# Hyena's inverse transform in paired frequencies, and a later place for its readers

## The chip, the cores and the metric

One core of a Trainium2 chip runs the whole program. The metric is the time of one execution on the device, in microseconds. Before the change it is 2467.48 us, the median of three runs (2467.28 to 2470.25).

## The reference, cut to what matters

A two-layer backbone: an even layer (attention beside a gated short convolution), an odd layer (Hyena), each followed by an MLP. The change lies in the odd layer's long convolution, which is computed by a transform of twice the length:

```python
def bidir_long_conv(u, filt, skip):
    b, n, ch = u.shape                                   # n = 256, ch = 2048
    k2 = jnp.concatenate([filt[:, :ch], filt[::-1, ch:]], axis=0)
    uf = jnp.fft.rfft(u.astype(jnp.float32), n=2 * n, axis=1)
    kf = jnp.fft.rfft(k2, n=2 * n, axis=0)
    y = jnp.fft.irfft(uf * kf[None], n=2 * n, axis=1)[:, :n]
    return (y + u.astype(jnp.float32) * skip.astype(jnp.float32)).astype(u.dtype)

def hyena_mixer(h, w_in, conv_w, conv_b, filt, skip):
    p = depthwise_conv(h @ w_in, conv_w) + conv_b
    x0, x1, v = jnp.split(p, 3, axis=-1)
    return x0 * bidir_long_conv(x1 * v, filt, skip)
```

## The kernel before

All large products are cut into **units** of 512 output columns. A unit u streams 2048 x 512 weights in four quarters kg = 0 to 3 of 1 MB each. Each quarter passes through a fixed chain: SyncE issues its DMA into `w_raw` (slot kg, L414), ScalarE copies it to `w_hi` (`hi`, L1401), VectorE makes the remainder `w_lo` (`lo`, L884), TensorE multiplies with both (`gemm`, L521: per quarter 32 matmuls of 256 columns on w_hi and 16 on w_lo). `w_hi` and `w_lo` have two slots, so a quarter is made while the one two before it is in use. The accumulators of a unit are the four banks `acc`; the next unit starts in a bank once VectorE has copied it away (`fetch`, L924, semaphore psum_free).

VectorE's order in a unit is fixed by `body(u, ...)`: tiles, lo(u,2), `mid`, tiles, lo(u,3), tiles, lo(u+1,0), tiles, `fetched` (the copies), lo(u+1,1), `post`. The "tiles" are pieces of the modulation vectors' product: 0.5 MB tiles of `mod_rest` that SyncE loads into two slots of `m_raw` (L403) and VectorE multiplies and sums (L892, semaphore m_steps). The eight tiles of a Hyena group are spread 2, 3, 3 over its three units. SyncE's queue is in order: `unit` issues the four quarters' DMAs, each behind a wait for lo_done of the unit before, and behind the third and the fourth quarter's the unit's own tiles; a tile's DMA waits until VectorE has finished the tile two before it.

The odd layer has four groups j of 512 channels, three units each (x1, v and x0, from unit U_D = 45 on), then the output product (U_ODOUT). The first group is written out, the other three are a loop. In a group: `x1_in`, `v_in` and `x0_in` are short convolutions on VectorE in the `post` place of each unit (12 to 16 operations of 256 elements). TensorE transposes u in the third unit (`turn`) and behind it does the forward transform into the four `aux` banks. `product(j)` on VectorE multiplies with the filter's spectrum, from `kf` and, loaded into `uT` once the forward transform has read it, from the second half of k_freq. `inverse(j-1)` runs on TensorE in the next group's first unit, behind quarter 1: 16 fp32 matmuls, each recorded as two passes, of 256 columns, into aux[0] and aux[1]. `convolved(j-1)` on VectorE reads them in the `mid` place of the same unit (adds the skip, gates with x0, makes the high and low parts with ScalarE's `y_high` between). For the last group both are in the first unit of the output product, which needs the result at its quarter 3.

Of the kernel before, what the change touches and what calls it, by code (L numbers as in the profile page):

```python
# [29 lines left out]
ds = bass.ds  # L30
# [126 lines left out]
def bass_dit_kernel(nc, x_in, ctx_in, vec_in, tab_in, fwd_in, rope_in, inv_in, small_in, fw3_in, decay_in,  # L157
                    mod_first, mod_rest, ffn_w1, ffn_w2, ev_w_in, ev_w_out, od_w_in, od_w_out, out):
    stack = ExitStack()
    with stack:  # L160
# [50 lines left out]
        fwd_first = early_b[:, 12:14, :]  # L211
        sq_early = early_b[:, 14:16, :].rearrange("p k (h t) -> p (k h) t", h=2)
        fwd = scr[:, 1024:2048].rearrange("p (t f) -> p t f", t=2)
        inv = late[:, :].rearrange("p (r t) -> p r t", r=4)
        rope = late

        fh = late[0:FHID, 0:2 * T].rearrange("p (i t) -> p i t", i=2)
# [289 lines left out]

        @block.tensor
        def _(pe):
            def gemm(u, rhs, ready=None, with_ctx=False, mid=None, first=False, opening=False, closing=False, banks=acc):  # L510


                def product(part, kg, ft, kc, a):
                    k = 4 * kg + kc
                    w = (w_hi if part == "hi" else w_lo)[:, kg % 2, kc * 512 + ft * P:kc * 512 + ft * P + P]
                    start, stop = k == 0 and part == "hi" and a == 0, k == 15 and part == "lo"
                    if with_ctx:
                        mm = pe.matmul(aux[ft][:, 0:T], w, act_b[:, k, a:a + T], start=start, stop=stop)  # L518
                        if stop:
                            mm.then_inc(ctx_full, 1)  # L520
                    return pe.matmul(banks[ft][:, 0:T], w, rhs[:, k, a:a + T], start=start, stop=stop)  # L521

                def bank(ft):
                    if not first:
                        pe.wait_ge(psum_free, u * 4 + (ft - 3))

                for kg in range(4):
                    pe.wait_ge(hi_done, u * 4 + (kg + 1))
                    if ready is not None and not opening:
                        s, base, per = ready  # L530
                        pe.wait_ge(s, base + per * 4 * (kg + 1))
                    if closing and kg == 3:
                        for ft in range(4):
                            for kc in range(4):
                                for a in (0, T):
                                    mm = product("hi", kg, ft, kc, a)
                            if ft == 3:
                                mm.then_inc(hi_used, 1)
                            if ft == 0:
                                pe.wait_ge(lo_done, u * 4 + 4)  # L540
                            for kc in range(4):
                                mm = product("lo", kg, ft, kc, 0)
                            mm.then_inc(psum_full, 1)
                        continue
                    if opening:
                        s, base, per = ready
                        for kc in range(4):
                            pe.wait_ge(s, base + 4 * kg + kc + 1)
                            for ft in range(4):
                                if kg == 0 and kc == 0:  # L550
                                    bank(ft)
                                for a in (0, T):
                                    mm = product("hi", kg, ft, kc, a)
                    else:
                        for ft in range(4):
                            if kg == 0:
                                bank(ft)
                            for kc in range(4):
                                for a in (0, T):
                                    mm = product("hi", kg, ft, kc, a)  # L560
                    mm.then_inc(hi_used, 1)
                    pe.wait_ge(lo_done, u * 4 + (kg + 1))
                    for ft in range(4):
                        for kc in range(4):
                            mm = product("lo", kg, ft, kc, 0)
                        if kg == 3:
                            mm.then_inc(psum_full, 1)
                    if kg < 3:
                        mm.then_inc(ws_free, 1)
                    if kg == 1 and mid:  # L570
                        mid()

            def gemm_wide(u, rhs, ready, banks, opening=False):

# [249 lines left out]
            def inverse(j):  # L824

                pe.wait_ge(yf_ready, j * 2 + 2)
                for ct in range(4):
                    for r in range(4):
                        mm = pe.matmul(aux[ct // 2][:, ct % 2 * T:ct % 2 * T + T], yf[:, r, ct * P:ct * P + P],  # L829
                                       inv[:, r, :], start=(r == 0), stop=(r == 3))  # L830
                    mm.then_inc(y_full, 1)

            def turn(j):
# [8 lines left out]
            def hyena(j, first=False):  # L842
                for n in range(3):
                    gemm(j * 3 + (U_D + n), act_a, (normed, 48, 1),
                         mid=(None if first else (lambda: inverse(j - 1)), None, lambda: turn(j))[n],
                         opening=first and n == 0)
                pe.wait_ge(ut_ready, j * 2 + 2)
                for r in range(4):
# [23 lines left out]
        def _(dve):  # L872
# [436 lines left out]
            next_input(3, 48, 1, 96, "mix_g", U_D)  # L1309


            def od_conv(dst, col, j):

                conv(dst, None, lambda k: j * 4 + (VEC["od_conv"][0] + 48 * k + col), j * 4 + (VEC["od_conv_b"][0] + col))
# [17 lines left out]
                load_sums(j * 3 + (U_D + 2))  # L1332
                od_conv(lambda ft: x0_blk[:, ft, :], 0, j)

            def product(j):

                dve.wait_ge(u_full, j * 4 + 4)
                flat = worked[:, :, :].rearrange("p f t -> p (f t)")
                for hf in range(2):
                    dve.wait_ge(k_landed[hf], j * 16 + 16)  # L1340
                    kr, ki = ((kf, uT)[hf][:, i, :] for i in range(2))
                    t0, t1 = flat[:, 0:512], flat[:, 512:1024]
                    own.done(TT(yf[:, hf, :], aux[hf][:, :], kr, ALU.mult))
                    if hf:
                        dve.wait_ge(yf_ready, j * 2 + 1)
                    a = own.done(TT(t0, aux[2 + hf][:, :], ki, ALU.mult))
                    own.done(TT(yf[:, 2 + hf, :], aux[hf][:, :], ki, ALU.mult))
                    b = own.done(TT(t1, aux[2 + hf][:, :], kr, ALU.mult))
                    own.wait(a)
                    own.done(TT(yf[:, hf, :], yf[:, hf, :], t0, ALU.subtract))  # L1350
                    own.wait(b)
                    TT(yf[:, 2 + hf, :], yf[:, 2 + hf, :], t1, ALU.add).then_inc(yf_ready, 1)

            def convolved(j):

                for ct in range(4):
                    dve.wait_ge(y_full, j * 4 + (ct // 2 * 2 + 2))
                    mark = own.done(STT(out=center(ct), in0=u_blk[:, ct, :], scalar=vec[:, ds(j * 4 + (VEC["skip"][0] + ct), 1)],
                                        in1=aux[ct // 2][:, ct % 2 * T:ct % 2 * T + T], op0=ALU.mult, op1=ALU.add))
                for ct in range(4):  # L1360
                    own.wait(mark - 3 + ct)
                    TT(worked[:, ct, :], center(ct), x0_blk[:, ct, :], ALU.mult).then_inc(b_val, 1)
                low(lambda ft: ds(j * 4 + ft, 1), j * 4 + 80)

            def hyena(j, first=False):
                for n, post in enumerate((x1_in, v_in, x0_in)):
                    body(j * 3 + (U_D + n), lambda: sums(j * 3 + (U_D + n)), lambda: post(j),
                         j + MU_D, share(n, 3, 1), slots=NARROW,
                         mid=None if n or first else (lambda: convolved(j - 1)))
                product(j)  # L1370

            hyena(0, True)
            with own.loop(3, 50, 1) as j:
                hyena(j)
            clear_squares(119)
            gate = 96 + 32
            body(U_ODOUT, lambda: residual(U_ODOUT, 0, gate), lambda: x_squares(20, 120), mid=lambda: convolved(3))
# [19 lines left out]
        def _(act):  # L1397
# [195 lines left out]
            head_high(N_Q - 2)  # L1593
            copy_turned(2 * N_Q - 1)
            head_high(N_Q - 1)
            act.dma_start(late[:, :], inv_in).then_inc(inv_landed, 16)
            act.dma_start(scr[:, 1024:2048], fwd_in).then_inc(inv_landed, 16)

            for j in range(2):
# [32 lines left out]

            def hyena(j, first=False):
                for n in range(3):
                    body(j * 3 + (U_D + n), mid=None if n or first else (lambda: y_high(j - 1)),
                         late_mid=(lambda: turned(j)) if n == 2 else None)
                act.dma_start(kf[:, :, :], k_dram[ds(j, 1), :, 0:4:2, :].rearrange("o p r c -> (o p) r c"))\
                    .then_inc(k_landed[0], 16)
# [22 lines left out]
def constants():  # L1661
# [7 lines left out]
    tau = np.arange(T)  # L1669
    theta = np.pi * (2 * np.arange(T) + 1) / NF  # L1670
    c, s = np.cos(np.outer(tau, theta)), np.sin(np.outer(tau, theta))
    fwd = np.concatenate([c, -s], axis=1).reshape(2, P, 2 * T).transpose(1, 0, 2)
    inv = (np.concatenate([c.T, -s.T], axis=0) / T).reshape(4, P, T).transpose(1, 0, 2)
    pick = np.tile(np.eye(32, 2), (4, 1))
    tab = np.concatenate([np.eye(P), np.ones((P, P)), pick], axis=1).astype(f4)
    axis = HEAD_DIM // 2
# [7 lines left out]
    for a, pos in enumerate((row, col)):  # L1684
# [6 lines left out]
            perm[other + np.arange(q), lo + np.arange(q)] = 1  # L1691
    back = np.zeros(T, f4)
    back[1:] = -t_norm[:-1]
    return feats.T.copy(), -t_norm, back, tab, fwd.reshape(P, -1).astype(f4), inv.reshape(P, 4 * T).astype(f4), \
        np.concatenate([cos, sin, perm], axis=1).astype(f4)


# [51 lines left out]
```

## Time and profile before

| | us |
|---|---|
| median of three runs | 2467.48 |
| the profiled execution | 2467.65 |
| its span | 2465.9 |
| TensorE busy | 2372.1 |
| VectorE busy | 1823.9 |
| ScalarE busy | 1015.1 |
| records of the inverse (L829), each | 0.38, 128 of them |

"Busy" counts an instruction from its start to its end, and TensorE's overlap each other; the distance from one start to the next is what a matmul costs. The times below are microseconds from the span's start. Groups are numbered by j, 0 to 3; groups 1 to 3 are the loop. Group 2 runs from 1454.5 to 1540.4.

### The profile page before, as it was taken

The numbers are of one execution on the slowest core, as the hardware profiler recorded it, in microseconds if no ns is written. First come the engines' busy times: TensorE is split into PE (matmuls) and PEld (weight loads), VectorE is DVE, ScalarE is ACT, GpSimd is POOL, SyncE is SP. The second block draws the span as 40 slices with busy tenths as digits, with TensorE's granted clock in tenths as the row PEclk, the third lists the DMA queues.
The fourth block names the chain that finished last, engine by engine and source line by source line (L and its number), as shares of the span: only waits on it lengthen the run. The fifth ranks groups of instructions, "written<-read, shape, count | busy, mean of one in ns | idle before, by whom it ended". The sixth has DMA issues, their size and how long they took to land.

```text
span 2465.9 us, 37957 instructions
## 1 busy us (share of the span) xinstructions
PE 2372.1 (96%) x14656; PEld 2073.9 (84%) x14656; DVE 1823.9 (74%) x2439; ACT 1015.1 (41%) x963; POOL 0.2 (0%) x4
## 2 busy tenths in 40 slices
PE   6899799998999999999989999999899999999997
PEld 2369478997888888888889989999788888888887
DVE  3557769988888888888888777875878655665565
ACT  4432334434444444444443223233444444444444
POOL 0000000000000000000000000000000000000000
PEclk7789899998999999999999999999999999999999
DMA  9897178996888888888875566556677555555552
GB/s 355 279 327 284 51 267 326 344 339 242 303 292 312 321 299 302 298 320 316 294 260 183 208 225 220 197 196 211 216 283 267 185 190 203 187 178 194 193 189 102
DMA packets 266042, 613.82 MB, mean 249 GB/s; under 512 B 12208, under 2 KB 12336, under 8 KB 265456
## 3 DMA queue, kind: packets, MB, share of 16 engines
q1 hardware_dynamic: 260992, 602.08, 68.6%
q10 hardware_dynamic: 4912, 9.77, 1.1%
q8 instruction: 103, 1.69, 0.3%
q14 instruction: 35, 0.29, 0.0%
HBM read 605.51 MB, written 6.29 MB: 248 GB/s over the span
## 4 chain that ended last, share of the span: by engine, by line
PE 86%; DVE 6%; DMA 3%; ACT 2%; issue 1%; SPq 0%; DVEq 0%; ACTq 0%
PE acc L578 20%; PE aux L578 20%; PE acc L521 17%; PE acc L604 11%; PE aux L604 10%; PE aux L521 2%; PE aux L656 1%; DMA w_raw<-mod_first 1%; ACT w_hi L1401 1%; PE aux L829 1%; PE aux L850 1%; DMA w_raw<-od_w_in 1%; DMA scr<-k_freq 1%; PE aux L518 1%; DVE w_lo L884 1%
## 5 line engine op out<-in xcount | busy, mean ns | idle before, releaser
L884 DVE TENSOR_TENSOR w_lo<-w_raw,w_hi 128x2048 fp32r<-128x2048 f32 x372 | 849.6, 2290 | 260.1 <-ACT w_hi L1401 244.8
L1401 ACT ACTIVATE w_hi<-w_raw 128x2048 fp32r<-128x2048 f32 x372 | 710.1, 1912 | 625.1 <-PE acc L521 278.1
L578 PE MATMUL acc<-act_a,w_hi 128*128 128x512 f32 x1216 | 295.4, 396 | 6.7 <-issue 4.5
L578 PE MATMUL aux<-act_a,w_hi 128*128 128x512 f32 x1216 | 290.1, 391 | 0.0
L578 PEld LDWEIGHTS acc<-act_a,w_hi 128*128 128x128 f32 x1216 | 226.9, 191 | 53.5 <-issue 5.8
L521 PE MATMUL acc<-act_a,w_hi 128*128 128x256 f32 x1920 | 261.7, 287 | 6.1 <-DVE summed L924 3.6
L578 PEld LDWEIGHTS aux<-act_a,w_hi 128*128 128x128 f32 x1216 | 223.4, 188 | 43.3
L521 PEld LDWEIGHTS acc<-act_a,w_hi 128*128 128x128 f32 x1920 | 247.6, 194 | 9.4 <-issue 4.5
L578 PE MATMUL acc<-act_b,w_hi 128*128 128x512 f32 x1024 | 244.3, 391 | 0.0
L892 DVE SCALAR_TENSOR_TENSOR m_raw<-m_raw,wide 128x1024 f32<-128x1024 f32 x180 | 217.7, 1218 | 5.0 <-DMA m_raw<-mod_rest 4.7
L578 PEld LDWEIGHTS acc<-act_b,w_hi 128*128 128x128 f32 x1024 | 188.2, 188 | 36.4
L578 PE MATMUL aux<-act_b,w_hi 128*128 128x512 f32 x896 | 213.7, 391 | 0.0
L578 PEld LDWEIGHTS aux<-act_b,w_hi 128*128 128x128 f32 x896 | 164.7, 188 | 31.8
L892 DVE SCALAR_TENSOR_TENSOR scr<-scr,wide 128x1024 f32<-128x1024 f32 x140 | 169.2, 1219 | 0.0
L604 PEld LDWEIGHTS acc<-act_a,w_lo 128*128 128x128 f32 x1216 | 155.9, 191 | 5.9
L604 PEld LDWEIGHTS aux<-act_a,w_lo 128*128 128x128 f32 x1216 | 155.9, 191 | 5.9
L604 PE MATMUL aux<-act_a,w_lo 128*128 128x256 f32 x1216 | 157.7, 283 | 0.0
L604 PE MATMUL acc<-act_a,w_lo 128*128 128x256 f32 x1216 | 157.7, 283 | 0.0
L604 PEld LDWEIGHTS acc<-act_b,w_lo 128*128 128x128 f32 x1024 | 131.3, 191 | 5.0
L604 PE MATMUL acc<-act_b,w_lo 128*128 128x256 f32 x1024 | 132.8, 283 | 0.0
L521 PE MATMUL acc<-act_a,w_lo 128*128 128x256 f32 x960 | 132.1, 283 | 0.0
L521 PE MATMUL acc<-act_b,w_hi 128*128 128x256 f32 x1024 | 129.7, 284 | 0.0
(169 smaller groups left out, 2189.2 us busy)
## 6 DMA issues: line engine op xcount, KB each, us to landing
w_raw<-ffn_w SPq DMA_DIRECT2D x256, 1024.0 KB, 7.0
m_raw<-mod_rest SPq DMA_DIRECT2D x180, 512.0 KB, 6.4
scr<-mod_rest SPq DMA_DIRECT2D x140, 512.0 KB, 6.7
w_raw<-od_w_in SPq DMA_DIRECT2D x48, 1024.0 KB, 8.1
w_raw<-ev_w_in SPq DMA_DIRECT2D x36, 1024.0 KB, 9.2
w_raw<-mod_first SPq DMA_DIRECT2D x32, 1024.0 KB, 9.6
w_raw<-ev_w_out SPq DMA_DIRECT2D x16, 1024.0 KB, 10.0
w_raw<-od_w_out SPq DMA_DIRECT2D x16, 1024.0 KB, 5.1
```

Of the source, the lines that this page charges most:

```text
L518: mm = pe.matmul(aux[ft][:, 0:T], w, act_b[:, k, a:a + T], start=start, stop=stop)
L521: return pe.matmul(banks[ft][:, 0:T], w, rhs[:, k, a:a + T], start=start, stop=stop)
L578: return pe.matmul(banks[:, ft, :], w_hi[:, kg % 2, kc * 512 + ft * P:kc * 512 + ft * P + P], rhs[:, k, :], start=(k == 0), stop=False)
L604: mm = pe.matmul(banks[:, ft, 0:T], w_lo[:, kg % 2, kc * 512 + ft * P:kc * 512 + ft * P + P], rhs[:, k, 0:T], start=False, stop=(k == 15))
L656: mm = pe.matmul(aux[r][:, :], fwd_first[:, tt, r * P:r * P + P], (f_sum if r < 2 else f_dif)[:, tt, :], start=(tt == 0), stop=(tt == 1))
L829: mm = pe.matmul(aux[ct // 2][:, ct % 2 * T:ct % 2 * T + T], yf[:, r, ct * P:ct * P + P], inv[:, r, :], start=(r == 0), stop=(r == 3))
L850: mm = pe.matmul(aux[r][:, :], fwd[:, tt, r * P:r * P + P], uT[:, tt, :], start=(tt == 0), stop=(tt == 1))
L884: TT(w_lo[:, kg % 2, :], w_raw[:, kg, :], w_hi[:, kg % 2, :].bitcast(F32), ALU.subtract)\
L892: STT(out=raw, in0=raw, scalar=1.0, in1=wide[:, i % 2 * 1024:i % 2 * 1024 + 1024], op0=ALU.mult, op1=ALU.mult, accum_out=m_part[:, i:i + 1 ...
L1401: return act.activation(out_, in_, func, **kw)
```

## The change

- **Transform matrices.** The upper half of the frequencies is put in reverse order, so that row i of one half and row i of the other are a pair whose cosines and sines agree up to a sign that depends on the parity of the position. The inverse then needs only 128 columns for the even positions (from the pairs' sums) and 128 for the odd ones (from the differences). Its matrices take 512 columns of `late` instead of 1024.
- **Product.** It is split: `low_half(j)` stays where `product` was; `high_half(j)` computes the other half and then sums and differences of the two halves, ten operations of 512 in place of six. It stands in the `mid` place of the next group's first unit; for the last group it directly follows the loop.
- **Inverse.** Still 16 matmuls, of 128 columns. In the looped groups it moves from behind quarter 1 to behind quarter 2 of the first unit. For the last group it stays.
- **Readers.** `convolved` writes its sum to `worked` with positions put back in order (a step of two elements). In the looped groups it moves from `mid` of the first unit to ahead of `x1_in` in its `post` place; ScalarE's `y_high` moves behind hi(u+1,1). For the last group both stay.

```diff
-        inv = late[:, :].rearrange("p (r t) -> p r t", r=4)
+        inv = late[:, 0:512].rearrange("p (r t) -> p r t", r=4)
@@ gemm
                     if kg == 1 and mid:
                         mid()
+                    if kg == 2 and late_mid:
+                        late_mid()
@@ inverse
                 pe.wait_ge(yf_ready, j * 2 + 2)
                 for ct in range(4):
-                    for r in range(4):
-                        mm = pe.matmul(aux[ct // 2][:, ct % 2 * T:ct % 2 * T + T], yf[:, r, ct * P:ct * P + P],
-                                       inv[:, r, :], start=(r == 0), stop=(r == 3))
+                    for odd in range(2):
+                        a = ct % 2 * T + odd * P
+                        for r in (odd, odd + 2):
+                            mm = pe.matmul(aux[ct // 2][:, a:a + P], yf[:, r, ct * P:ct * P + P], inv[:, r, :],
+                                           start=(r < 2), stop=(r >= 2))
                     mm.then_inc(y_full, 1)
@@ hyena, TensorE
-                         mid=(None if first else (lambda: inverse(j - 1)), None, lambda: turn(j))[n],
+                         mid=(lambda: turn(j)) if n == 2 else None,
+                         late_mid=None if n or first else (lambda: inverse(j - 1)),
@@ VectorE
-            def product(j):
+            def times(j, hf):
+
+                dve.wait_ge(k_landed[hf], j * 16 + 16)
+                kr, ki = ((kf, uT)[hf][:, i, :] for i in range(2))
+                a = own.done(TT(yf[:, hf, :], aux[hf][:, :], kr, ALU.mult))
+                own.done(TT(flat[:, 0:512], aux[2 + hf][:, :], ki, ALU.mult))
+                own.done(TT(yf[:, 2 + hf, :], aux[hf][:, :], ki, ALU.mult))
+                own.done(TT(flat[:, 512:1024], aux[2 + hf][:, :], kr, ALU.mult))
+                return a
+
+            def low_half(j):
                 dve.wait_ge(u_full, j * 4 + 4)
+                a = times(j, 0)
+                own.wait(a + 1)
+                own.done(TT(yf[:, 0, :], yf[:, 0, :], flat[:, 0:512], ALU.subtract))
+                own.wait(a + 3)
+                own.done(TT(yf[:, 2, :], yf[:, 2, :], flat[:, 512:1024], ALU.add))
+
+            def high_half(j):
+
+                own.wait(own.last())
+                a = times(j, 1)
+                for i, op in ((0, ALU.subtract), (1, ALU.add)):
+                    t = flat[:, 512 * i:512 * i + 512]
+                    own.wait(a + 1 + 2 * i)
+                    own.wait(own.done(TT(t, yf[:, 2 * i + 1, :], t, op)))
+                    own.wait(own.done(TT(yf[:, 2 * i + 1, :], yf[:, 2 * i, :], t, ALU.subtract)))
+                    TT(yf[:, 2 * i, :], yf[:, 2 * i, :], t, ALU.add).then_inc(yf_ready, 1)
@@ convolved
-                    mark = own.done(STT(out=center(ct), in0=u_blk[:, ct, :], scalar=vec[:, ds(j * 4 + (VEC["skip"][0] + ct), 1)],
-                                        in1=aux[ct // 2][:, ct % 2 * T:ct % 2 * T + T], op0=ALU.mult, op1=ALU.add))
+                    by_parity = [ap.rearrange("p (s odd) -> p odd s", odd=2) for ap in (worked[:, ct, :], u_blk[:, ct, :])]
+                    y = aux[ct // 2][:, ct % 2 * T:ct % 2 * T + T].rearrange("p (odd s) -> p odd s", odd=2)
+                    mark = own.done(STT(out=by_parity[0], in0=by_parity[1],
+                                        scalar=vec[:, ds(j * 4 + (VEC["skip"][0] + ct), 1)], in1=y,
+                                        op0=ALU.mult, op1=ALU.add))
@@ hyena, VectorE
+                def after(n):
+                    if n == 0 and not first:
+                        convolved(j - 1)
+                    (x1_in, v_in, x0_in)[n](j)
+
+                for n in range(3):
+                    body(j * 3 + (U_D + n), lambda: sums(j * 3 + (U_D + n)), lambda: after(n),
                          j + MU_D, share(n, 3, 1), slots=NARROW,
-                         mid=None if n or first else (lambda: convolved(j - 1)))
-                product(j)
+                         mid=None if n or first else (lambda: high_half(j - 1)))
+                low_half(j)
@@ hyena, ScalarE
-                    body(j * 3 + (U_D + n), mid=None if n or first else (lambda: y_high(j - 1)),
+                    body(j * 3 + (U_D + n), None if n or first else (lambda: y_high(j - 1)),
                          late_mid=(lambda: turned(j)) if n == 2 else None)
```

## Rows read from the trace of the kernel before

**Rows 1.** The page, section 1: busy us, share of the span, instructions of each engine.
```profile
PE 2372.1 (96%) x14656; PEld 2073.9 (84%) x14656; DVE 1823.9 (74%) x2439; ACT 1015.1 (41%) x963; POOL 0.2 (0%) x4
```

**Rows 2.** Busy time by stretches, group 2: PE, PEld, DVE, ACT, POOL, PEclk, DMA share, GB/s.
```profile
1456.00:1542.00 86.00, 84.34 (x635) 79.28 (x634) 66.86 (x107) 25.29 (x18) 0.00 (x0) 1.00 0.59 208
```

**Rows 3.** Who waited for whom, 1340 to 1660: us in total, times, longest us.
```profile
PE acc L521 <- DVE summed L924: 2.7, 3, 1.1
```

**Rows 4.** Timeline, group 2, first unit: start us, length us, engine, line, operation, count.
```profile
1454.50 4.39 PE L521 MATMUL acc<-act_a,w_hi 128*128 128x256 f32 x32
...
1459.01 0.69 DVE L1343 TENSOR_TENSOR scr<-aux,scr 128x512 f32<-128x512 f32 x1
...
1462.01 0.69 DVE L1352 TENSOR_TENSOR scr<-scr,worked 128x512 f32<-128x512 f32 x1
1463.40 0.69 DVE L1343 TENSOR_TENSOR scr<-aux,scr 128x512 f32<-128x512 f32 x1 [0.70 <-DMA scr<-k_freq]
...
1464.49 2.08 PE L521 MATMUL acc<-act_a,w_lo 128*128 128x256 f32 x16
...
1467.14 7.17 PE L829 MATMUL aux<-late,scr 128*128 128x256 f32 x32 [0.57 <-DVE scr L1352]
...
1473.97 4.18 PE L521 MATMUL acc<-act_a,w_hi 128*128 128x256 f32 x32
```

**Rows 5.** Timeline, TensorE, early: 128 columns at half clock; one column at full clock.
```profile
6.55 6.26 PE L637 MATMUL aux<-tab,silu 128*128 128x128 f32 x32 [0.19 <-DVE silu L1056]
...
248.97 1.16 PE L736 MATMUL aux<-tab,scr 128*128 128x1 f32 x9 [1.31 <-ACT scr L1401]
```

**Rows 6.** Timeline, VectorE, attention: the second waits for the first.
```profile
270.79 0.68 DVE L1169 TENSOR_TENSOR scr<-scr,late 128x512 f32<-128x512 f32 x1
271.50 0.69 DVE L1170 TENSOR_TENSOR scr<-scr,worked 128x512 f32<-128x512 f32 x1
```

**Rows 7.** Timeline, group 2: the end of convolved and what follows it.
```profile
1474.47 0.87 DVE L1358 SCALAR_TENSOR_TENSOR summed<-scr,vec,aux 128x256 f32<-128x256 f32 x2 [2.58 <-PE aux L829]
...
1477.94 1.22 DVE L892 SCALAR_TENSOR_TENSOR m_raw<-m_raw,wide 128x1024 f32<-128x1024 f32 x1
```

**Rows 8.** Timeline, group 2: second unit, up to the third's start.
```profile
1485.66 4.00 PE L521 MATMUL acc<-act_a,w_hi 128*128 128x256 f32 x32
...
1492.86 2.29 DVE L884 TENSOR_TENSOR w_lo<-w_raw,w_hi 128x2048 fp32r<-128x2048 f32 x1
1495.07 1.22 DVE L892 SCALAR_TENSOR_TENSOR m_raw<-m_raw,wide 128x1024 f32<-128x1024 f32 x1
...
1497.11 1.73 SPq L414 DMA_DIRECT2D w_raw<-od_w_in  x3
...
1504.08 1.91 ACT L1401 ACTIVATE w_hi<-w_raw 128x2048 fp32r<-128x2048 f32 x1 [6.70 <-DMA w_raw<-od_w_in]
...
1509.95 2.29 PE L521 MATMUL acc<-act_a,w_hi 128*128 128x256 f32 x17 [1.08 <-DVE summed L924]
```

**Rows 9.** Timeline, the last group's product and inverse.
```profile
1635.60 0.69 DVE L1352 TENSOR_TENSOR scr<-scr,worked 128x512 f32<-128x512 f32 x1
...
1636.25 2.08 PE L521 MATMUL acc<-act_b,w_lo 128*128 128x256 f32 x16
...
1638.17 7.07 PE L829 MATMUL aux<-late,scr 128*128 128x256 f32 x32
```

**Rows 10.** Busy time by stretches behind TensorE's stop at 552.3; PEclk follows POOL.
```profile
552.30:554.30 2.00, 0.02 (x1) 0.00 (x0) 1.91 (x6) 1.19 (x4) 0.00 (x0) 1.00 1.07 416
554.30:562.80 8.50, 2.23 (x6) 1.42 (x6) 3.80 (x16) 5.09 (x8) 0.00 (x0) 0.50 0.60 229
```

**Rows 11.** Timeline, TensorE, the start of Hyena's first unit.
```profile
1288.97 6.74 PE L521 MATMUL acc<-act_a,w_hi 128*128 128x256 f32 x32 [2.38 <-DVE act_a L1040]
1295.55 2.08 PE L521 MATMUL acc<-act_a,w_lo 128*128 128x256 f32 x16
```

More of the change, by code:

```diff
@@ L509, in _, with gemm @@
         def _(pe):
-            def gemm(u, rhs, ready=None, with_ctx=False, mid=None, first=False, opening=False, closing=False, banks=acc):
+            def gemm(u, rhs, ready=None, with_ctx=False, mid=None, late_mid=None, first=False, opening=False, closing=False, banks=acc):
                 def product(part, kg, ft, kc, a):
@@ L1309, in _ @@
             next_input(3, 48, 1, 96, "mix_g", U_D)
+            flat = worked[:, :, :].rearrange("p f t -> p (f t)")
             def od_conv(dst, col, j):
@@ L1333, in x0_in @@
                 od_conv(lambda ft: x0_blk[:, ft, :], 0, j)
-            def product(j):
-                dve.wait_ge(u_full, j * 4 + 4)
[L1338 to L1352, printed above, removed]
+            def times(j, hf):
[6 more added lines that the diff above has]
+                return a
@@ L1354, in convolved @@
             def convolved(j):
+                own.wait(own.last())
                 for ct in range(4):
                     dve.wait_ge(y_full, j * 4 + (ct // 2 * 2 + 2))
-                    mark = own.done(STT(out=center(ct), in0=u_blk[:, ct, :], scalar=vec[:, ds(j * 4 + (VEC["skip"][0] + ct), 1)],
-                                        in1=aux[ct // 2][:, ct % 2 * T:ct % 2 * T + T], op0=ALU.mult, op1=ALU.add))
+                    by_parity = [ap.rearrange("p (s odd) -> p odd s", odd=2) for ap in (worked[:, ct, :], u_blk[:, ct, :])]
[3 more added lines that the diff above has]
+                                        op0=ALU.mult, op1=ALU.add))
@@ L1360, in convolved @@
                 for ct in range(4):
                     own.wait(mark - 3 + ct)
-                    TT(worked[:, ct, :], center(ct), x0_blk[:, ct, :], ALU.mult).then_inc(b_val, 1)
+                    TT(worked[:, ct, :], worked[:, ct, :], x0_blk[:, ct, :], ALU.mult).then_inc(b_val, 1)
                 low(lambda ft: ds(j * 4 + ft, 1), j * 4 + 80)
             def hyena(j, first=False):
-                for n, post in enumerate((x1_in, v_in, x0_in)):
-                    body(j * 3 + (U_D + n), lambda: sums(j * 3 + (U_D + n)), lambda: post(j),
+                def after(n):
+                    if n == 0 and not first:
+                        convolved(j - 1)
+                    (x1_in, v_in, x0_in)[n](j)
@@ L1368, in hyena @@
+                for n in range(3):
+                    body(j * 3 + (U_D + n), lambda: sums(j * 3 + (U_D + n)), lambda: after(n),
                          j + MU_D, share(n, 3, 1), slots=NARROW,
-                         mid=None if n or first else (lambda: convolved(j - 1)))
-                product(j)
+                         mid=None if n or first else (lambda: high_half(j - 1)))
+                low_half(j)
             hyena(0, True)
-            with own.loop(3, 50, 1) as j:
+            with own.loop(3, 54, 1) as j:
@@ L1374, in _ @@
                 hyena(j)
+            high_half(3)
             clear_squares(119)
@@ L1595, in _ @@
             head_high(N_Q - 1)
-            act.dma_start(late[:, :], inv_in).then_inc(inv_landed, 16)
+            act.dma_start(late[:, 0:512], inv_in).then_inc(inv_landed, 16)
             act.dma_start(scr[:, 1024:2048], fwd_in).then_inc(inv_landed, 16)
@@ L1671, in constants @@
     c, s = np.cos(np.outer(tau, theta)), np.sin(np.outer(tau, theta))
-    fwd = np.concatenate([c, -s], axis=1).reshape(2, P, 2 * T).transpose(1, 0, 2)
-    inv = (np.concatenate([c.T, -s.T], axis=0) / T).reshape(4, P, T).transpose(1, 0, 2)
+    back_c, back_s = c[:, :P - 1:-1], s[:, :P - 1:-1]
+    fwd = np.concatenate([c[:, :P], back_c, -s[:, :P], back_s], axis=1).reshape(2, P, 2 * T).transpose(1, 0, 2)
+    inv = (np.stack([c[0::2, :P], c[1::2, :P], -s[0::2, :P], -s[1::2, :P]]) / T).transpose(2, 0, 1)
     pick = np.tile(np.eye(32, 2), (4, 1))
@@ L1693, in constants @@
     back[1:] = -t_norm[:-1]
-    return feats.T.copy(), -t_norm, back, tab, fwd.reshape(P, -1).astype(f4), inv.reshape(P, 4 * T).astype(f4), \
+    return feats.T.copy(), -t_norm, back, tab, fwd.reshape(P, -1).astype(f4), inv.reshape(P, 2 * T).astype(f4), \
         np.concatenate([cos, sin, perm], axis=1).astype(f4)
```

## The prediction

> **What bounds the kernel now.** I read the page first: TensorE is busy 96% of the span, VectorE 74% [rows 1]. Then the busy time by stretches: in one of the Hyena groups that the change touches (86 us each), TensorE is busy 84.3 us at full clock, VectorE 66.9 and ScalarE 25.3, and the DMA share is 0.59 [rows 2]. So TensorE sets the pace, and only what shortens TensorE's own stream, or keeps it from waiting, can gain. The list of waits shows what TensorE waits for there: three times, 2.7 us together, for the copies that free its banks [rows 3]. The timeline of group 2 shows the other wait: the 16 w_lo matmuls from 1464.49 take 1.92 us (as those of the last group do, 1636.25 to 1638.17), so TensorE could go on at 1466.41, but the inverse starts at 1467.14, 0.73 us late, behind the product [rows 4, 9]. In the other two looped groups (inverses at 1381.77 and 1553.00) that is 0.51 and 0.68 us; the last inverse, at 1638.17, does not wait [rows 9].
>
> I write S0, S1, S2 for the moments at which TensorE starts a group's first, second and third unit: 1454.50, 1485.66 and 1509.95 in group 2 [rows 4, 8].
>
> **The inverse.** Before: 32 records of 256 columns, from 1467.14 to 1473.97, 6.83 us or 0.213 each [rows 4]. After: again 32 records (16 fp32 matmuls in two passes), of 128 columns. Streaming alone halves to 0.107. What may not halve is the weight load, one per record. Bounds: records of a single column start 0.11 us apart ((1.16 - 0.25)/8, 0.25 being a record's own length in that group) [rows 5]; records of 128 columns at half clock 0.19 to 0.21 apart, so streaming-bound there [rows 5]. The nearest row is the w_lo stream: 256 columns in one pass, also 0.107 us of streaming with a load of 128 columns for each, and it takes 1.92/16 = 0.120 [rows 9]; a quarter of a unit, 48 such matmuls, is 5.76 us. I take 0.120: 3.84 us, 2.99 less for each of four inverses, 12.0 in all (3.3 each at 0.11).
>
> The Trainium skill's page "TensorE: Matmul & The Clock Gate", section "Back-to-back issue gap", gives about 81 ns for each pair of load and matmul at 128 columns. By that figure, an estimate, the inverse would take 2.6 us and the whole sum be 5 us smaller; no row here has fp32 records that close together.
>
> **The product, split.** VectorE now does the low half (6 operations of 512) ahead of lo(u,2) and the high half (10) behind it. Independent operations start 0.60 us apart (five steps from 1459.01 to 1462.01) [rows 4]; one that waits for the one before it starts 0.71 after it [rows 6]. Low half: from S0+4.51, 3.6 us, to S0+8.1. lo(u,2) takes 2.2 (start to next start: 1492.86 to 1495.07) [rows 8], to S0+10.3. The second half of k_freq is there at S0+8.9 [rows 4], so it delays nothing. High half: 4 x 0.60 + 4 x 0.71 + 0.60 + 0.69 = 6.5, so it ends at S0+16.8. TensorE, having done three quarters of the unit instead of two, asks for it at S0 + 11.91 + 5.76 = S0+17.67. The wait of 0.73 goes, with a margin of 0.8 us. lo(u,3) moves from behind convolved to about S0+18, TensorE wants it at S0+25: covered. The four added operations lie beside TensorE's work.
>
> **The readers of the inverse, moved.** convolved (4 + 4 + 4 operations) goes from the middle of the first unit to behind lo(u+1,1), ahead of x1_in. Its price without waits: its second pair starts at 1474.47 and the next work at 1477.94, 3.47 us, and the first pair is 0.8 more: 4.3 us [rows 7]. Its reads and writes with a step of two floats are not in the trace; bounds are nothing and the same again for the four scalar_tensor_tensor (4 x 0.4 = 1.6 us). I take nothing, since the count of elements is the same.
>
> Who stands behind it? The timeline of the second unit is the heart of the argument [rows 8]. VectorE: x1_in, then lo(u+1,2) at 1492.86, then a modulation tile at 1495.07. SyncE may issue the unit's last modulation tile, and behind it in its queue the weights of the third unit, only once this tile's m_steps has come: 1497.11, though their buffer was long free. They land; ScalarE splits them at 1504.08; then lo(u+2,0), one more tile, the copies, and TensorE starts at 1509.95. From lo(u+1,2) to TensorE this chain is 17.1 us (16.5 in group 1, 17.1 in group 3), all in series. TensorE itself needs only 23.04 us for the unit (4 x 5.76), but the chain takes 24.29 from S1 (23.74 in group 1), and that is the bank wait of rows 3. So the second unit already hangs on VectorE's chain, and convolved is now put into it: S1 to S2 becomes 24.3 + 4.3 = 28.6 (28.0 in group 1). y_high on ScalarE, now behind hi(u+1,1), delays hi(u+1,2) from S1+4.0 to about S1+6.2 and is covered (TensorE wants it at S1+11.5).
>
> S1 moves ahead by 2.99 and the lost wait: 3.50, 3.72, 3.67 us in groups 1 to 3. So S2 moves by +0.8, +0.6, +0.6: **+2.0 us** for the three. What the inverse gains is handed over to a stop of TensorE before the third unit of 5.0, 5.5 and 5.5 us in place of 0.5, 1.1 and 1.1. From S2 to the next S0 nothing changes.
>
> **The last inverse.** It stays in its place, and the whole product, now 16 operations, is ahead of it. Before, the last operation starts at 1635.60 and the inverse at 1638.17, 1.9 us after its end at 1636.3 [rows 9]. After: 4 more operations (2.4) and 5 waits of 0.11 end it at about 1639.3: the inverse starts 1.15 late and is 2.9 to 3.0 shorter: **-1.8 us**. The units behind it are TensorE's own, so this one stays.
>
> **The clock.** A stop of 5 us is longer than any in this stage. When TensorE stopped at 552.3, its granted clock was still 1.00 up to 554.3 and 0.50 afterwards: it fell some 2 us into a stop [rows 10]. The skill's same page, section "Part 1: The HAM clock gate", has the engine throttled when idle and released by activity; the trace agrees. After the stop ahead of Hyena the first 32 matmuls of 256 columns take 6.58 us (1288.97 to 1295.55) instead of 32 x 0.120 = 3.84 [rows 11], 2.7 more. At half clock a stream that needs 0.120 needs 0.213, so 5 us of half clock cost 2.2. Bounds: 0, as the present stops of 1 us cost, and 2.7. I take 2.2 for each of three stops: **+6.6 us**.
>
> **The sum.** 2.0 - 1.8 + 6.6 = +6.8 us on the profiled execution's 2467.65 (span 2465.9 and 1.75 around it), which is 0.17 above the median of 2467.48: 2474.3 in the terms of the median. The half-megabyte of constants that becomes a quarter lands during attention with nobody waiting: nothing.
>
> **Rivals.**
> - The clock holds, or falls and rises inside the stops. For it: stops of 1 us don't lower it. Against: rows 10. Then +0.2: 2467.7 (2466.3 to 2469). Chance 0.15.
> - The chain does not carry convolved, because the weights of the third unit get issued earlier than I read. The inverse gains 12.0 and three waits of 1.9 together, less 1.15 in the last: 2454.7. Against: the order of SyncE's queue in all three groups. Chance 0.13. It is also the case of a change that does what its halved columns promise.
> - The strided operands cost what one more pass would: 1.6 us in each looped convolved, all of it in the chain, and longer stops: 2479. Place: between lo(u+1,1) and x1_in. It decides from any surcharge on, as that stretch has no slack. Chance 0.10.
> - The forecast, 0.62, with its own range 2470.5 to 2477.
>
> **How the numbers follow.** The likeliest case gives 2474.3. The range takes in the held clock and most of the strided case, and leaves out the kept gain: 2466.5 to 2479. A measurement of this kernel can tell about 0.2%, 4.9 us, from no change. Slower by more: 0.53 of the forecast's 0.62 (the rest lies under +4.9) and the strided case, 0.63. Within: 0.09 + 0.15 = 0.24. Faster: 0.13.
>
> **What would show it.** Inverse: 32 records in about 3.8 us, no wait on the product in groups 1 to 3, 1.1 us in the last. Third unit: TensorE idle before it for 5 us behind "summed" copies, with lo(u+1,2) at S1+11.5. Weights of the third unit issued 0.3 us after a modulation tile. Granted clock 0.5 for some us after each S2. Wrong if S1 to S2 stays near 24 us, if the inverse still takes over 5 us, or if the clock stays at 1.00.

## The result, and the profile after

| | before | after |
|---|---|---|
| median of 22 runs each, us | 2468.93 | 2473.15 |
| lowest to highest | 2463.25 to 2471.46 | 2464.99 to 2480.75 |
| profiled execution's span | 2465.9 | 2473.5 |
| one inverse, from its first record to the start of the matmul behind it | 6.83 | 3.49 |

The ratio of the two is 1.0017, with a 95% interval of 1.0009 to 1.0024: 4.2 us slower, by 2.2 to 5.9. It is a loss that can just be told from nothing, and less than the 0.2% (4.9 us) that the forecast took as the least it could tell.

TensorE's busy share is 95% now, in the page's first section, against 96% in [rows 1]. It is busy for 13.3 us less, but 7.3 of these lie before 300 us, where the change does not reach (252.3 us busy before, 245.0 after), so the share alone proves nothing:

```profile
PE 2358.8 (95%) x14656; PEld 2070.1 (84%) x14656; DVE 1835.0 (74%) x2455; ACT 1015.4 (41%) x963; POOL 0.2 (0%) x4
```

The first unit of group 2, in the timeline of after (start, length, engine, line, operation; L1346 to L1369 are the product, L833 the inverse), corresponds to [rows 4]:

```profile
1460.06 4.39 PE L521 MATMUL acc<-act_a,w_hi 128*128 128x256 f32 x32
...
1462.03 0.68 DVE L1346 TENSOR_TENSOR scr<-aux,scr 128x512 f32<-128x512 f32 x1
...
1468.81 0.69 DVE L1346 TENSOR_TENSOR scr<-aux,scr 128x512 f32<-128x512 f32 x1
...
1474.71 0.69 DVE L1369 TENSOR_TENSOR scr<-scr,worked 128x512 f32<-128x512 f32 x1
...
1475.81 2.08 PE L521 MATMUL acc<-act_a,w_lo 128*128 128x256 f32 x16
...
1477.73 3.73 PE L833 MATMUL aux<-late,scr 128*128 128x128 f32 x32
1481.22 4.08 PE L521 MATMUL acc<-act_a,w_hi 128*128 128x256 f32 x32
```

The reader sees three things. The inverse starts at S0+17.67, the moment quarter 2 is done (1475.81 + 1.92), without a wait. The product's high half has ended 2.3 us earlier. And the 32 records take 3.49 us, 0.109 each; half of the 0.213 of 256 columns, which is what streaming alone would leave, is 0.107.

The second unit of the same group, which corresponds to [rows 8]:

```profile
1487.05 4.00 PE L521 MATMUL acc<-act_a,w_hi 128*128 128x256 f32 x32
1487.59 2.28 DVE L889 TENSOR_TENSOR w_lo<-w_raw,w_hi 128x2048 fp32r<-128x2048 f32 x1
1489.79 1.65 DVE L1378 SCALAR_TENSOR_TENSOR worked<-scr,vec,aux 128x256 f32<-128x256 f32 x4
...
1494.04 1.38 DVE L1227 TENSOR_SCALAR scr<-summed,vec 128x256 f32<-128x256 f32 x4
...
1498.51 2.28 DVE L889 TENSOR_TENSOR w_lo<-w_raw,w_hi 128x2048 fp32r<-128x2048 f32 x1
...
1502.75 1.92 SPq L414 DMA_DIRECT2D w_raw<-od_w_in  x3
...
1508.17 2.08 PE L521 MATMUL acc<-act_a,w_lo 128*128 128x256 f32 x16
1509.17 1.91 ACT L1428 ACTIVATE w_hi<-w_raw 128x2048 fp32r<-128x2048 f32 x1 [10.40 <-DMA w_raw<-od_w_in]
...
1515.04 6.79 PE L521 MATMUL acc<-act_a,w_hi 128*128 128x256 f32 x32 [4.78 <-DVE summed L929]
1521.67 2.08 PE L521 MATMUL acc<-act_a,w_lo 128*128 128x256 f32 x16
```

convolved stands from 1489.79 to 1494.04, 4.25 us, and everything behind it is later. lo(u+1,2) is at S1+11.46. The third unit's weights are issued at S1+15.7, when TensorE has a third of the unit left. S2 is at S1+27.99. TensorE is done at 1510.09 and starts again at 1515.04. The list of waits for the stretch 1340 to 1665 sums this up: us in total, times, longest. It corresponds to [rows 3], which had 2.7 us:

```profile
PE acc L521 <- DVE summed L929: 18.1, 4, 6.0
```

Of the four, three are the stops of 4.9, 4.8 and 6.0 us; the fourth, 2.45 us, is the one of group 0 (the kernel before had 0.88 us there, just ahead of the stretch of [rows 3]). Busy time by stretches around the stop at 1510 (the number behind POOL's is the granted clock):

```profile
1508.00:1514.30 6.30, 2.25 (x19) 2.05 (x18) 3.09 (x2) 3.82 (x2) 0.00 (x0) 1.00 1.06 397
1514.40:1521.00 6.60, 5.96 (x28) 5.97 (x29) 6.60 (x16) 0.00 (x0) 0.00 (x0) 0.50 0.73 261
1521.20:1530.00 8.80, 8.80 (x75) 8.80 (x75) 6.48 (x12) 3.84 (x3) 0.00 (x0) 1.00 0.17 54
```

The clock falls to half (1.2 GHz) towards the end of the stop, and TensorE works at half speed for the next 6 us; its first 32 matmuls take 6.63 us from start to next start. The same happens behind the other two stops.

Where the 7.6 us between the two profiled spans are, from the starts of the units:

| stretch | before | after | difference |
|---|---|---|---|
| group 0 (same code in both up to the product at its end) | 80.38 | 83.37 | +2.99 |
| group 1, S0 to next S0 | 85.15 | 87.72 | +2.57 |
| group 2 | 85.91 | 88.14 | +2.23 |
| group 3 | 85.85 | 89.09 | +3.24 |
| first unit of the output product | 30.32 | 26.99 | -3.33 |

Group 0's difference is put down to chance: its code did not change, but its own stop before the third unit was 2.45 us in this execution (0.88 before) and the clock fell there too. Another execution of the kernel after, below, has a stop of 1.71 us there, no fall, and a group 0 that is 0.85 us longer than before. Without group 0 the profile says +4.7, the medians say +4.2.

### The profile page after: what moved, and what is told of

Its sections match the earlier page's. It is cut to its first block, busy times and chain, and to the rows that moved or that the text cites. A ratio compares the mean times of both kernels' runs of the same rounds, so it can differ in the third digit from the quotient of the medians.

```text
span 2473.5 us, 37990 instructions
## 1 busy us (share of the span) xinstructions
PE 2358.8 (95%) x14656; PEld 2070.1 (84%) x14656; DVE 1835.0 (74%) x2455; ACT 1015.4 (41%) x963; POOL 0.2 (0%) x4
## 4 chain that ended last, share of the span: by engine, by line
PE 86%; DVE 7%; DMA 3%; ACT 2%; issue 2%; DVEq 0%; SPq 0%; ACTq 0%
PE acc L580 20%; PE aux L580 19%; PE acc L521 17%; PE acc L606 11%; PE aux L606 10%; PE aux L521 2%; PE aux L658 1%; DMA w_raw<-mod_first 1%; DMA w_raw<-od_w_in 1%; PE aux L855 1%; PE aux L518 1%; ACT w_hi L1428 1%; DVE summed L1040 1%; DVE w_lo L889 1%; DVE act_a L1045 1%
## 5 line engine op out<-in xcount | busy, mean ns | idle before, releaser
L521 PE MATMUL acc<-act_a,w_hi 128*128 128x256 f32 x1920 | 269.0, 292 | 21.6 <-DVE summed L929 18.1
L521 PEld LDWEIGHTS acc<-act_a,w_hi 128*128 128x128 f32 x1920 | 254.9, 200 | 24.9 <-DVE summed L929 16.3
L580 PEld LDWEIGHTS acc<-act_a,w_hi 128*128 128x128 f32 x1216 | 227.2, 191 | 53.2 <-issue 5.8
```

The lines of the kernel that those rows point to most:

```text
L580: return pe.matmul(banks[:, ft, :], w_hi[:, kg % 2, kc * 512 + ft * P:kc * 512 + ft * P + P], rhs[:, k, :], start=(k == 0), stop=False)
```

## The experiments

The theory: the readers of the inverse were put on a chain that decides when the third unit starts, VectorE's order and behind it SyncE's queue; the stop that this makes costs by its length and by the clock. The rivals: the added work of the product, wherever it stands; a move that is hidden; a clock that costs nothing.

Every ratio below is to the kernel before, measured again beside the experiment. The ratio with its interval is one estimate and the difference of the medians is another; they differ by up to 2.6 us here, and both are given where that matters.

**The move alone**, on the kernel before:

```diff
 # body's mid of the first unit, VectorE
-mid=None if n or first else (lambda: convolved(j - 1))
 # post of the first unit, VectorE; it writes to worked, as summed holds the new unit's sums
+def after(n):
+    if n == 0 and not first:
+        convolved(j - 1)
+    (x1_in, v_in, x0_in)[n](j)
 # ScalarE: y_high(j - 1) from mid to behind hi(u+1,1)
```

> The kernel before, with one part of the change: convolved(j-1) stands ahead of x1_in and ScalarE's y_high behind hi(u+1,1); the inverse and the product are as before. My theory (the second unit hangs on VectorE's chain lo(u+1,2), tile, SyncE's queue, weights of the third unit): the stop of TensorE before each third unit grows from 0.5 to 1.1 us by 4.3 to 4.8 to 5.4 us in the three looped groups, and the granted clock falls behind each, another 2.4 us. So 3 x 4.3 + 3 x 2.4 = +20 us on the kernel before, about 2489. The rival theory (the lost gain is the price of the split product and its ten more dependent operations): the moved readers are hidden, within 2 us of the kernel before.

Measured: 2487.84 us against 2467.79, ratio 1.0073 (1.0054 to 1.0091): +20 us by the medians, the forecast number, and +18 (13 to 22) by the ratio. Timeline of its group 2, second unit: convolved, lo(u+1,2), the weights' issue, and TensorE's start.

```profile
1500.41 1.65 DVE L1359 SCALAR_TENSOR_TENSOR worked<-scr,vec,aux 128x256 f32<-128x256 f32 x4
...
1509.12 2.29 DVE L884 TENSOR_TENSOR w_lo<-w_raw,w_hi 128x2048 fp32r<-128x2048 f32 x1
...
1513.36 1.78 SPq L414 DMA_DIRECT2D w_raw<-od_w_in  x3
...
1525.72 2.50 PE L521 MATMUL acc<-act_a,w_hi 128*128 128x256 f32 x10 [4.85 <-DVE summed L924]
```

Here no product is split and no inverse is shorter, and the stops are 5.5, 4.9 and 5.4 us, with the clock falling behind each. The move is the cause of the stops. (These four readers write to consecutive elements and take 1.65 us, the same as the ones with a step of two in the kernel after: this step costs nothing.)

**The readers elsewhere**, on the kernel after:

```diff
 # VectorE, body, first unit of groups 1 to 3
                 mod_tiles(part[3], slots)
+                if gap:
+                    gap()          # convolved(j - 1), no longer in post
                 fetched()
 # ScalarE: y_high(j - 1) between hi(u+1,0) and hi(u+1,1)
```

> The kernel after, but convolved(j-1) stands ahead of the copies of the same unit (behind lo(u+1,0) and the tile), where VectorE sits idle for 3.5 us waiting for TensorE, and y_high between hi(u+1,0) and hi(u+1,1). The same operations in the same number. My theory: 3.5 of its 4.3 us are hidden there, so S1 to S2 is about 25 us, the stop before the third unit 1 to 2 us, and the clock stays at 1.00. That gives back 3 x 3.5 + 3 x 2.4 = 18 us: about 2455, 14 us below the kernel before. The rival (more work on VectorE, wherever it stands): within 3 us of the kernel after, 2473.

Measured: 2458.74 us, 0.9968 of the kernel before (0.9953 to 0.9984), 8 to 9 us below it and 12 to 14 below the kernel after. The clock stays at 1.00 in the three groups. It is not the full 18 us, and the timeline of its group 2 shows why (end of the first unit, then the start of the third):

```profile
1474.29 1.65 DVE L1380 SCALAR_TENSOR_TENSOR worked<-scr,vec,aux 128x256 f32<-128x256 f32 x4
...
1478.55 1.41 DVE L931 COPY summed<-acc 128x256 f32<-128x256 f32 x4
1479.02 4.10 PE L521 MATMUL acc<-act_a,w_hi 128*128 128x256 f32 x32 [1.35 <-DVE summed L931]
...
1503.01 2.18 PE L521 MATMUL acc<-act_a,w_hi 128*128 128x256 f32 x16 [0.70 <-DVE summed L931]
```

The readers don't fit into the hole entirely: the copies come 1.35 us late (0.9 in group 3, none in group 1), and 1.5, 0.7 and 1.3 us of stop are left before the third units. The last inverse waits 1.5 us, too. Same number of operations, 12 to 14 us less: the place, not the work, was the loss.

**SyncE's queue**, on the kernel after; VectorE, ScalarE and TensorE unchanged:

```diff
 def hyena(j, before, old=NARROW):                      # SyncE
+    t = mods(j + (MU_D - 1), EIGHT)
+    own = (t[0:2], t[2:4], t[5:8])
+    earlier = (before, t[0:2], t[0:4] + t[4:5])         # tile 4 behind the third unit's first weights
     for n, col in enumerate((1, 2, 0)):
         unit(j * 3 + (U_D - 3 + n), od_w_in, 0, j * 512 + (col * D_MODEL - 512),
-             mods(j + (MU_D - 1), share(n, 3, 1)),
-             mods(j + (MU_D - 1), share(n - 1, 3, 1)) if n else before, slots=NARROW, old=None if n else old)
+             own[n], earlier[n], slots=NARROW, old=None if n else old)
```

> The kernel after, with SyncE's queue changed in one place: the second unit's last modulation tile is issued behind the third unit's first weights instead of ahead of them. VectorE's order is untouched. My theory (the weights wait in SyncE's queue for a tile's m_steps): the weights of the third unit are issued about 12 us earlier, the stops before the third units (5.0, 5.0, 6.2 us) go and with them the falls of the clock (2.4 each): about -23 us on the kernel after, 2450. It should gain in group 0 too, 1 to 2 us. The rival (VectorE's own sequence lo, tile, lo, tile, lo, tile, copies is too long by itself): the stops shrink by less than 2 us each, 2465 or more.

Measured: 2451.16 us, 0.9922 of the kernel before (0.9900 to 0.9943), 22 us below the kernel after (23 by the ratios). SyncE's queue around its second unit of group 2 (S1 is 1477.63), and all that TensorE waited for from 1340 to 1665:

```profile
1475.60 1.06 SPq L414 DMA_DIRECT2D w_raw<-od_w_in  x2
1492.69 0.35 SPq L403 DMA_DIRECT2D m_raw<-mod_rest  x1
```

```profile
PE aux L835 <- DVE scr L1371: 2.4, 1, 2.4
```

The second of the two transfers from 1475.60 is the third unit's first quarter: issued before S1, not 15.7 us behind it. Every second unit now takes 23.04 us. The readers stand where they stood in the kernel after and nothing waits for them. So it took both: the readers ahead of lo(u+1,2), and a queue that ties the weights to what VectorE does behind it.

**Busy in the stop**, on the kernel after. The computation is complete; what is added is not used.

```diff
+                    if n == 1 and not first:
+                        for _ in range(38):
+                            pe.matmul(aux[2][:, 0:T], act_a[:, 0, 0:P], act_a[:, 1, 0:T], start=True, stop=True)
```

> The kernel after, with 38 more matmuls of 256 columns (0.120 us each, 4.6 us together) on TensorE between the second and the third unit of the looped groups, into a bank that nobody reads. They fill the stop without shortening the chain. Their results are not used. If the clock's fall is a part of the loss as forecast (2.2 to 2.7 us for each of three): the clock stays at 1.00, S2 stays where it is, and the time falls by 7 us to about 2466. If half clock costs nothing net (its time is taken from slack later on): unchanged, 2473. If the fall of the clock has another cause than the stop, the clock still falls to 0.5 there and the time stays or grows.

Measured: 2468.84 us, 1.0006 of the kernel before (0.9996 to 1.0015). The busy time around its S2 of group 2 (1509.66):

```profile
1504.70:1509.60 4.90, 4.72 (x40) 4.52 (x38) 3.77 (x5) 2.92 (x2) 0.00 (x0) 1.00 0.98 365
1509.70:1516.00 6.30, 6.30 (x52) 6.30 (x53) 6.30 (x14) 1.91 (x1) 0.00 (x0) 1.00 0.68 240
```

S1 to S2 is 28.0 to 28.1 us in all three groups, as in two of the kernel after's (its third has 29.2), and the clock stays at 1.00 behind the stops. So the half clock is gone, and 4.3 us with it by the medians, 2.7 by the ratios. In the traces: groups 1 to 3 are 8.5 us shorter together, and the first unit of the output product is 3.9 us longer. Its waits show the reason for the second:

```profile
PE aux L833 <- DVE scr L1372: 2.0, 1, 2.0
```

The last inverse waits 2.0 us for the product, and there the clock did fall for 3.4 us. In the kernel after it waits for nothing, because VectorE was not slowed by the half clock when TensorE was: its product starts at S0+1.3 there (1638.58 against 1637.29), and at S0+3.7 here. Part of what the clock takes is so given back.

The other traces bear this out. Where the clock was low for 6.8 us behind the last stop (the kernel after, and the half-filled stop below), the last inverse waits for nothing. Where it was low for 3.4 us (the kernel after again, below), it waits 1.05 us. Where it did not fall there, the wait is 1.05 to 2.4 us, in seven traces of the split product.

Since the chip and the hour differ from one set of runs to the next, the same pair was run again side by side.

> The kernel after, unchanged, on the same chip as the next two, so that the price of the clock is read within one session. Theory: 1.0017 of the kernel before, three falls of the clock behind the stops of 5 us.

Measured: 2472.19 us, 1.0009 of the kernel before (1.0001 to 1.0018). Stops of 6.1, 5.3 and 4.7 us, three falls of the clock; the last inverse waited 1.05 us.

> Again 38 idle-filling matmuls (4.6 us) in the three stops; their results are not used. In the first run of this kernel the last inverse waited 2.0 us, which it doesn't in the kernel after, whose third unit runs partly at half clock. Theory: three falls at 2.4 us less 2.0 at the last inverse leave a net of 5 us: ratio 0.998 to the kernel after. Rival (the falls cost nothing net): 1.000.

Measured: 2471.46 us, 1.0001 of the kernel before (0.9992 to 1.0011). No fall of the clock behind the stops. The two medians are only 0.7 us apart, the two ratios 0.0008 (2 us), each with an interval of about that width. So the falls' net price, over both pairs, is 2 to 3 us (0.0011 and 0.0008 of the time); the 4 to 5 us that single traces show is not confirmed, and zero is not excluded. In this execution S1 to S2 was 28.6 to 29.2 us, up to 1.2 longer than in the first, without another edit. What moves is the time from the issue of the third unit's weights to ScalarE's split of them: 6.4 to 6.5 us in the first execution, 7.0 to 7.6 in this one.

> 18 such matmuls (2.2 us) in each stop, so that 2.8, 2.8 and 4 us of stop are left; their results are not used. In the halving in place, stops of 3.5 us made the clock fall. Theory: S2 stays, the clock falls behind one to three of the stops, and the time lies between the two others. If only the length of the stop beyond some 4 us counted, the clock would stay at 1.00 in the first two.

Here 18 matmuls. Measured: 2470.76 us, 1.0010 (1.0000 to 1.0020). By the median it lies just under both others, by the ratio beside the unfilled one: the three can't be told apart. The stops that were left are 3.5, 3.6 and 2.7 us, and the clock fell behind all three: a stop need not be 4 us long. The falls lasted 3.4, 3.4 and 6.8 us, against twice 6.8 and once 3.4 with nothing filled in; each is one execution's.

**The halving alone**, at the places of the kernel before:

```diff
 # the kernel after, with
+mid=(None if first else (lambda: inverse(j - 1)), None, lambda: turn(j))[n]     # TensorE, behind quarter 1
+low_half(j)
+high_half(j)                                                                     # both behind the third unit
 # convolved and y_high in mid of the first unit
```

> The other part of the change alone: the inverse in 128 columns and the product of 16 operations, but all at the places of the kernel before (whole product behind the third unit, inverse behind quarter 1, readers in mid of the first unit). Theory: the inverse is 3.3 us shorter, but the product ends at about S0+15.4 (second half of k_freq at S0+8.9, then 6.5 us) while TensorE asks at S0+11.9, so it waits 3.5 us in place of 0.5 to 0.7 in the three looped groups and about 2 in the last; S1 to S2 as before. Net -0.5 each and -1.3 in the last, -3 us: 2465 if the clock stays, up to 2472 if it falls in those stops of 3.5 us. Rival (the late place of the inverse was not needed, the halving alone gives what it promises): -13 us, 2455.

Measured: 2472.90 us, 1.0013 (1.0003 to 1.0024). The waits and one stretch of its group 2 behind the inverse's start (1474.86; clock as above):

```profile
PE aux L833 <- DVE scr L1368: 12.5, 4, 3.5
```

```profile
1476.40:1479.70 3.30, 3.30 (x18) 3.30 (x17) 1.49 (x3) 0.00 (x0) 0.00 (x0) 0.50 0.38 84
```

Waits of 3.5, 3.4, 3.6 and 2.1 us: the halved inverse waits out what it saves, and the clock falls behind each. The time is at the upper end of what was expected, so the late place of the inverse was needed.

**The queue, elsewhere.** The same edit of SyncE's queue on the kernel before:

> The kernel before with only SyncE's queue changed (the second unit's last modulation tile behind the third unit's first weights). Theory: the stops before the third units (0.9 in group 0, 0.5, 1.1, 1.1) go and nothing else moves: -3.6 us, 2464. Rival (the order pays by itself, for instance because loads spread better over the group): -8 us or more.

Measured: 2463.00 us, 0.9982 (0.9972 to 0.9992), 4 to 6 us less; the small stops are gone. The interval reaches from 2.0 to 6.9 us, so the expected 3.6 is in it and the 8 of the rival is not. On the halving in place:

> The halving at the old places with SyncE's queue repaired. Theory: 3.6 us less than the halving in place, so about 2461, and thus some 10 us more than the kernel after with the queue repaired: that is what the split of the product and the late inverse are worth once the queue does not swallow it (3 waits of 3.5). Rival (the split is worth nothing): 2451.

Measured: 2465.15 us, 0.9989 (0.9979 to 0.9998), 4 us above what was expected: the inverses still wait 2.8, 3.1, 3.3 and 1.1 us, and the clock falls behind the first three. It is 14 us above the kernel after with the same queue, and not below the kernel before with it: without the late place the halving brings nothing. And both repairs together:

> Both repairs on the kernel after: readers ahead of the copies, and the third unit's first weights ahead of the tile. Theory: with the queue repaired the readers stood on no path any more, so their second place gains nothing, and it delays the copies of the first unit by about 1 us in two groups: 2451 to 2455, not below the kernel with the queue repaired alone. Rival (the two stretches add up): 2440 or less.

Measured: 2454.04 us, 0.9945 (0.9929 to 0.9962); two copies come late by 0.9 and 1.1 us. The repairs do not add up: once the weights are early, the readers are on no path.

## Why the prediction was right

The time (2473.15 against 2474.3 forecast), the sign and the chain behind it were right, but the change of the median was +4.2 where the sum said +6.8. By the forecast's own split that lies in the case "within 0.2%", which had 0.24, and not in "slower by more", which had 0.63. That the time came within 1.2 us is in part luck: 22 runs put the kernel before 1.45 us above the median that the sum started from. Term by term:

- **The inverse.** Forecast 3.84 us, measured 3.49. The term was mis-sized by 0.35 in each of four: the w_lo stream's 0.120 was the wrong nearest row, 0.109 is close to the pair of bounds, 0.107 of streaming and 0.11 for records of one column. The third bound, 0.19 "at half clock" [rows 5], rests on no row of the clock: the profile shows 1.00 for 6 to 13 us. What speaks for a lower clock there is the load, 0.33 us a piece against 0.19 in the inverse; the sum did not use it. The 81 ns that the Trainium skill's page "TensorE: Matmul & The Clock Gate", section "Back-to-back issue gap", gives are not reached here.
- **The product, split.** Right: low half 3.6 us, lo 2.2, high half 6.6 (1468.81 to 1475.40), no wait in groups 1 to 3. The margin of 0.8 us was 0.6 in group 2 of the busy stop, where the clock stays up, and 2.3 here, as at half clock TensorE was late against VectorE.
- **The readers on the chain.** Right, and it is the cause of the loss. Forecast 4.3 us for convolved, measured 4.25; lo(u+1,2) at S1+11.46 against S1+11.5; stops of 5.0, 5.0 and 6.2 us, start to start, against 5.0, 5.5 and 5.5. The move alone, the other place and SyncE's queue, three edits with one mechanism, confirm it.
- **The last inverse.** Forecast -1.8, measured -3.33. This term was off by the most, 1.5 us. The wait of 1.15 us that was priced did not come in the profiled execution. In the kernel after's second execution it did, with 1.05 us, and the unit was 2.0 us shorter than before, close to the forecast. What the sum did not see is that its two terms are tied: after a fall of the clock TensorE alone is slow, so VectorE stands ahead of it at the group's end, and the longer the fall, the shorter this wait.
- **The clock.** It falls three times, as said. Gross, at the first 32 matmuls of the third units, it costs 2.2, 2.7 and 2.4 us (6.14, 6.63 and 6.35 us against 3.94 in the kernel with the busy stop), 7.3 against the 6.6 forecast. Net of what comes back, the medians give 2 to 3 us. The sum counted it in full.
- **The balance.** Groups 1 to 3: +8.0 in the trace against 2.0 + 6.6. The first units are 12.2 us shorter together, 3 x 3.34 + 1.9 = 11.9 of it from the shorter inverse and the lost waits. The second units are 13.0 us longer (S1 to S2 28.1, 28.0 and 29.2 us against 23.7, 24.3 and 24.3), and the third 7.3, the clock's price. Without that price the three groups are 0.7 us longer: what the inverse gave went into the stops.

Of the rivals, the strided operands are refuted by 1.65 us with and without the step. The kept gain did come, as soon as the queue was changed: the kernel after is 11.8 us below the kernel before when both have the new queue (2451.16 and 2463.00; 15 by the ratios), and the rival's sum was 12.8. The held clock is the kernel with the busy stop: +0.2 forecast, and +1.0 and +2.1 by its medians against the kernel before.

Left open: how much of the clock's gross price is paid in the median of many runs, since the two pairs of runs cannot tell 1 us from 4. Nor does any run show why the same load takes 6.4 us in one execution and 7.6 in another.

## What to carry to other kernels

Before work is moved "behind" something on an engine that has slack, follow the in-order queue of every engine that waits for that one: here a DMA queue held a 1 MB load behind a smaller one (0.5 MB) whose permit came late in VectorE's order, and 4.3 us of VectorE work became some 4.3 us of TensorE's standing still. The engine's busy share (74%) says nothing on this; the row that does is the issue time of the load against the time its buffer came free. And where a change shortens the bound engine and gains nothing, look for the stop that grew by the same amount: with the queue repaired, a small edit, the same change was worth some 11 to 15 us, by the way of comparing.

## What the runs showed of the hardware

- Fp32 matmuls of 128 columns, with a load for each pass, run at 0.109 us a pass at full clock (32 in 3.49 us), half of the 0.213 of 256 columns: the loads hide nearly whole. In the w_lo stream of this kernel, which runs 256 columns in a single pass, it is 0.120.
- In the Hyena groups of the traces, the granted clock fell to half (1.2 GHz) behind every stop of TensorE of 2.7 to 6.1 us, though each stood alone in a stream otherwise dense, and stayed low for 3.4 or 6.8 us. Of nine stops of 1.85 to 2.45 us five did it (2.45 us in group 0 of the kernel after, 1.85 in group 0 of the halving in place) and four did not (1.92 us in group 0 of the move alone, 2.38 at the last inverse with the third unit's weights first). Stops of up to 1.7 us left it at 1.00.
- A fall of the clock slows TensorE and not VectorE: while 32 matmuls take 6.63 us in place of 3.94, VectorE's lo takes 2.28 us as at full clock. So a later wait for VectorE shrinks, and a part of the price comes back (the 2.0 us at the last inverse).
- A scalar_tensor_tensor of 256 fp32 elements with a step of two in one read and in the write takes what one with consecutive elements takes: 4 in 1.65 us. The Trainium skill's page "SBUF — State Buffer", section "Door 1: The DMA port swizzle", says that two hits in a line of 16 bytes keep full bandwidth; the trace agrees.
